# FFN up steps: the RMSNorm applied to h in place from the fifth step on, and another schedule of the ada units

### Which function is being tuned?

```python
def _swiglu(h, w_up, w_down):
    a, b = jnp.split(h @ w_up, 2, axis=-1)
    return (jax.nn.silu(a) * b) @ w_down
...
    mod = (jax.nn.silu(c) @ w_ada[l] + b_ada[l]).reshape(B, N_SUB, 3, D_MODEL)[:, :, :, None, :]

    def pre(t, i):
        return _rms_norm(t, g_norm[l, i]) * (1.0 + mod[:, i, 1]) + mod[:, i, 0]

    x = x + 0.5 * mod[:, 0, 2] * _swiglu(pre(x, 0), w_ff_up[l, 0], w_ff_down[l, 0])
    ...
    x = x + 0.5 * mod[:, 2, 2] * _swiglu(pre(x, 2), w_ff_up[l, 1], w_ff_down[l, 1])
```

### What does the change do?

From the up step i = 4 (`NORM_AT`) on, `h` holds the finished norm with shift, and the matmuls have 320 columns. DVE writes x times rstd to `normed` (a region that g_lo takes only later), four blocks after each of steps 0 and 1; ACT applies scale and shift there, four blocks after each of steps 1 and 2; then, behind step 2's work, ACT copies each block over `h_hi` as step 3's second half has read it, and DVE writes `h_lo`. Step 4 waits for each block. In steps 4 to 21 ACT takes the silu from PSUM and DVE multiplies it with the other half from PSUM. The ada units begin at step 4, with two in steps 6, 9, 12 and 15. The diff:

```diff
--- before.py
+++ after.py
@@ -73,8 +73,9 @@
 
 SUMMED = {(0, 0): (3, 4, 5, 6), (0, 1): (8, 9, 10, 11), (1, 0): (12, 13, 14, 15), (1, 1): (17,)}
 PAIR_STEPS = {2: (3, 6)}
-FIRST_SUM = 1
-SUM_STEPS = (10, 18, 25, 29)
+NORM_AT = 4
+UNIT_STEPS = sorted([*range(4, UP), *range(6, 18, 3)] + [*range(UP, UP + DOWN)] * 2)
+SUM_STEPS = (12, 18, 25, 29)
 AHEAD = 2
 
 
@@ -84,9 +85,7 @@
 
 def sums_at(l, f, i):
 
-    if i < FIRST_SUM:
-        return []
-    units = [i - FIRST_SUM] if i < UP else [UP - FIRST_SUM + 2 * (i - UP) + j for j in range(2)]
+    units = [u for u, at in enumerate(UNIT_STEPS) if at == i]
     return [divmod(u, 8) for u in units if u < 8 * len(SUMMED[l, f])]
 
 
@@ -110,7 +109,7 @@
     return [b // 4 for b in pairs_at(l, f, i) if b % 4 == 3 and i < UP + DOWN] + list(SUMMED[l, f][at:at + 1])
 
 
-SELECT_STEPS = {2: 10, 3: 18, 4: 25, 5: 29, 8: 18, 9: 20, 10: 27, 12: 18, 13: 25, 14: 29, 17: 12}
+SELECT_STEPS = {2: 10, 3: 18, 4: 25, 5: 29, 8: 18, 9: 20, 10: 27, 12: 18, 13: 25, 14: 29, 17: 14}
 
 
 def selects_at(l, f, i):
@@ -272,6 +271,7 @@
         g_hi = nc.alloc_sbuf_tensor_at("g_hi", [P, FB, TOK], F32R, offset=at)
         g_lo = nc.alloc_sbuf_tensor_at("g_lo", [P, FB, TOK], F32R, offset=at + FB * TOK * 4)
         after_g = at + 2 * FB * TOK * 4
+        normed = nc.alloc_sbuf_tensor_at("normed", [P, KB, TOK], F32, offset=at + (FB + 11) * TOK * 4)
         ada_raw = [nc.alloc_sbuf_tensor_at(f"ada_raw{s}", [P, 1024], F32, offset=after_g + 4096 * s) for s in range(RING)]
         at_rows = after_g + 4096 * RING
         ada_rows = nc.alloc_sbuf_tensor_at("ada_rows", [P, 256], F32, offset=at_rows)
@@ -344,6 +344,8 @@
         ada_used = sem("ada_used")
         unit_summed, pick_ready = sem("unit_summed"), sem("pick_ready")
         acc_cleared = sem("acc_cleared")
+        norm_scaled, norm_shifted = sem("norm_scaled"), sem("norm_shifted")
+        block_read, norm_hi, norm_lo = sem("block_read"), sem("norm_hi"), sem("norm_lo")
         rows_copied = sem("rows_copied")
         mod_turned = sem("mod_turned")
         mod_taken = sem("mod_taken")
@@ -745,19 +747,25 @@
             def up_step(l, s, j, between=None):
 
                 u = s % 2
+                f, i = (0, s) if s < S_UP2 else (1, s - S_UP2)
+                cols = TOKS if i < NORM_AT else TOK
                 banks(l, s, j)
 
                 def block(hf, k):
                     o = hf * W_STD + k * P
-                    return three(ps[:, 2 * u + hf, 0:TOKS], w_hi[u][:, o:o + P], w_lo[u][:, o:o + P],
-                                 h_hi[:, k, :], h_lo[:, k, :], k == 0, k == KB - 1)
+                    return three(ps[:, 2 * u + hf, 0:cols], w_hi[u][:, o:o + P], w_lo[u][:, o:o + P],
+                                 h_hi[:, k, 0:cols], h_lo[:, k, 0:cols], k == 0, k == KB - 1)
 
                 for hf in range(2):
                     if hf == 1 and between:
                         between()
                     half_ready(l, s, j, hf)
                     for k in range(KB):
+                        if i == NORM_AT and hf == 0:
+                            pe.wait_ge(norm_lo, (2 * l + f) * KB + k + 1)
                         mm = block(hf, k)
+                        if i == NORM_AT - 1 and hf == 1 and k < KB - 1:
+                            mm.then_inc(block_read, 1)
                 mm.then_inc(step_done, 1)
 
             def first_up_step(l, s, n, sq0):
@@ -1229,12 +1237,36 @@
 
             def silu_up(l, s, j, f, i):
 
-                n = l * 2 * FB + f * FB + i
-                act.wait_ge(a_ready, n + 1)
+                act.wait_ge(a_ready, (2 * l + f) * NORM_AT + i + 1)
                 for g, (a, b) in enumerate(GROUPS):
                     last = act.activation(t_buf[:, s % 2, a:b], t_buf[:, s % 2, a:b], ACT.Silu,
                                           bias=shift_w[:, s % 2, 0, g:g + 1])
                 last.then_inc(silu_ready, 1)
+
+            def silu_direct(l, s, f, i):
+
+                nn = l * (STEPS // 2) + s // 2
+                act.wait_ge(step_done, 2 * nn + s % 2 + 3)
+                act.wait_ge(gf_ready, l * 2 * FB + f * FB + i + 1)
+                act.activation(t_buf[:, s % 2, :], ps[:, 2 * (s % 2), 0:TOK], ACT.Silu).then_inc(silu_ready, 1)
+
+            def norm_shift(l, f, kb):
+
+                act.wait_ge(norm_scaled, (2 * l + f) * KB + kb + 1)
+                for g, (a, b) in enumerate(GROUPS):
+                    last = act.activation(normed[:, kb, a:b], normed[:, kb, a:b], ACT.Identity,
+                                          bias=mod_col(g, 2 * f, 0, kb), scale=mod_col(g, 2 * f, 1, kb))
+                last.then_inc(norm_shifted, 1)
+
+            def norm_head(l, f, s, kb):
+
+                nn = l * (STEPS // 2) + s // 2
+                if kb < KB - 1:
+                    act.wait_ge(block_read, (2 * l + f) * (KB - 1) + kb + 1)
+                else:
+                    act.wait_ge(step_done, 2 * nn + s % 2 + 3)
+                act.wait_ge(norm_shifted, (2 * l + f) * KB + kb + 1)
+                act.activation(h_hi[:, kb, 0:TOK], normed[:, kb, :], ACT.Copy).then_inc(norm_hi, 1)
 
             def square_down(l, f, m, j=0):
                 n = (l * 3 + 2 * f) * KB + m + 2 * j
@@ -1257,11 +1289,20 @@
 
             def ffn(l, f, s0):
                 for i in range(UP):
-                    silu_up(l, s0 + i, 0, f, i)
+                    if i < NORM_AT:
+                        silu_up(l, s0 + i, 0, f, i)
+                    else:
+                        silu_direct(l, s0 + i, f, i)
                     split(l, s0 + i + 2)
                     for group in done_at(l, f, i):
                         copy_rows(group)
                     g_head(l, f, i)
+                    if i in (NORM_AT - 3, NORM_AT - 2):
+                        for kb in range(4 * (i + 3 - NORM_AT), 4 * (i + 4 - NORM_AT)):
+                            norm_shift(l, f, kb)
+                    if i == NORM_AT - 2:
+                        for kb in range(KB):
+                            norm_head(l, f, s0 + NORM_AT - 1, kb)
                 if f == 0:
                     act.wait_ge(lam_sums, l + 1)
                     act.activation(lam_s[:, 2:4], lam_s[:, 0:2], ACT.Exp).then_inc(lam_exp, 1)
@@ -1579,6 +1620,23 @@
                                                     t_buf[:, u, a:b], ALU.add, ALU.mult)
                 last.then_inc(gf_ready, 1)
 
+            def gate_direct(l, s, f, i):
+
+                u, n = s % 2, l * 2 * FB + f * FB + i
+                dve.wait_ge(silu_ready, n + 1)
+                dve.tensor_tensor(f_buf[:, u, :], ps[:, 2 * u + 1, 0:TOK], t_buf[:, u, :], ALU.mult).then_inc(gf_ready, 1)
+                dve.drain().then_inc(banks_free, 1)
+
+            def norm_scale(kb):
+
+                dve.tensor_tensor(normed[:, kb, :], x[:, kb, :], rstd[:], ALU.mult).then_inc(norm_scaled, 1)
+
+            def norm_tail(l, f, kb):
+
+                dve.wait_ge(norm_shifted, (2 * l + f) * KB + kb + 1)
+                dve.wait_ge(norm_hi, (2 * l + f) * KB + kb + 1)
+                dve.tensor_tensor(h_lo[:, kb, 0:TOK], normed[:, kb, :], h_hi[:, kb, 0:TOK], ALU.subtract).then_inc(norm_lo, 1)
+
             def g_tail(l, f, i):
 
                 dve.wait_ge(gh_ready, l * 2 * FB + f * FB + i + 1)
@@ -1605,14 +1663,30 @@
             def ffn(l, f, s0):
                 scales = f == 1 and l < DEPTH - 1
                 for i in range(UP):
-                    gate_scaled(l, s0 + i, 0, f, i)
-                    for part, k in sums_at(l, f, i):
+                    if i < NORM_AT:
+                        gate_scaled(l, s0 + i, 0, f, i)
+                    units = sums_at(l, f, i)
+                    for part, k in units[:1]:
                         sum_unit(l, f, part, k, 0)
-                    gate_product(l, s0 + i, 0, f, i)
+                    if i < NORM_AT:
+                        gate_product(l, s0 + i, 0, f, i)
+                    else:
+                        gate_direct(l, s0 + i, f, i)
                     split(l, s0 + i + 2)
-                    for part, k in sums_at(l, f, i):
+                    for part, k in units[:1]:
                         sum_unit(l, f, part, k, 1)
+                    for part, k in units[1:]:
+                        dve.drain()
+                        for g in range(2):
+                            sum_unit(l, f, part, k, g)
+                        dve.drain()
+                    if i == NORM_AT - 2:
+                        for kb in range(KB):
+                            norm_tail(l, f, kb)
                     g_tail(l, f, i)
+                    if i in (NORM_AT - 4, NORM_AT - 3):
+                        for kb in range(4 * (i + 4 - NORM_AT), 4 * (i + 5 - NORM_AT)):
+                            norm_scale(kb)
                     for group in selects_at(l, f, i):
                         take(group)
                     if f == 0:
```

### What did one profiled run look like?

How to read it: one execution, slowest core, us unless ns; L and a number is a source line. 1 busy time by engine, 2 the same in 40 slices (tenths; PEclk the granted TensorE clock), 3 DMA queues, 4 the chain that set the end, 5 groups by cost and what they waited for, 6 DMA issues and landing times.

```text
span 1330.3 us, 22565 instructions
## 1 busy us (share of the span) xinstructions
PE 1305.1 (98%) x9019; PEld 1208.7 (91%) x9019; DVE 1025.2 (77%) x1670; ACT 570.8 (43%) x976; POOL 101.5 (8%) x87
## 2 busy tenths in 40 slices
PE   5999999999999999999999999999999999999998
PEld 3999999977678999999999999998677799999998
DVE  3598988867676998989969998986876788956542
ACT  5334344334545543434344443432454554434431
POOL 1000000102102200000110000011120220000000
PEclk9999999999999999999999999999999999999999
DMA  9987779736323676779756776985542347655751
GB/s 339 302 255 217 217 231 287 257 122 210 135 96 104 187 228 206 236 210 285 233 156 208 225 224 201 293 254 190 175 160 97 114 129 225 203 145 141 192 156 40
DMA packets 323319, 262.23 MB, mean 197 GB/s; under 512 B 8320, under 2 KB 288464, under 8 KB 322960
## 3 DMA queue, kind: packets, MB, share of 16 engines
q1 hardware_dynamic: 322128, 257.65, 63.3%
q0 software_dynamic: 1088, 3.15, 0.6%
HBM read 256.31 MB, written 4.46 MB: 196 GB/s over the span
## 4 chain that ended last, share of the span: by engine, by line
PE 94%; DVE 1%; DMA 1%; SPq 1%; POOL 1%; issue 0%; DVEq 0%; ACT 0%; ACTq 0%
PE ps L662 24%; PE ps L664 24%; PE ps L663 24%; PE ps L895 4%; PE ps L858 3%; PE ps L900 3%; PE ps L896 3%; PE ps L700 1%; DMA ada_raw<-in_w_ada 1%; PE ps L825 1%; PE ps L684 1%; PE ps L921 1%; PE ps L778 1%; PE ps L779 1%; PE ps L783 1%; PE ps L659 1%
## 5 line engine op out<-in xcount | busy, mean ns | idle before, releaser
L1478 DVE TENSOR_TENSOR w_lo<-raw,w_hi 128x1024 fp32r<-128x1024 f32 (+1 forms) x304 | 389.7, 1322 | 42.9 <-ACT w_hi L1170 41.0
L662 PE MATMUL ps<-h_hi,w_hi 128*128 128x322 f32 x1344 | 418.2, 311 | 0.0
L664 PE MATMUL ps<-h_hi,w_lo 128*128 128x322 f32 x1344 | 417.0, 310 | 0.0
L663 PE MATMUL ps<-h_lo,w_hi 128*128 128x322 f32 x1344 | 416.3, 310 | 0.0
L1170 ACT ACTIVATE w_hi<-raw 128x1024 fp32r<-128x1024 f32 (+1 forms) x304 | 324.5, 1115 | 198.1 <-PE ps L664 181.7
L662 PEld LDWEIGHTS ps<-h_hi,w_hi 128*128 128x128 f32 x1344 | 253.3, 188 | 3.9 <-DVE w_lo L1478 2.2
L663 PEld LDWEIGHTS ps<-h_lo,w_hi 128*128 128x128 f32 x1344 | 254.3, 189 | 0.0
L664 PEld LDWEIGHTS ps<-h_hi,w_lo 128*128 128x128 f32 x1344 | 252.5, 188 | 0.0
L1235 ACT ACTIVATE t_buf<-t_buf,shift_w 128x256 f32<-128x256 f32 (+1 forms) x176 | 65.9, 422 | 360.3 <-DVE t_buf L1569 360.3
L662 PE MATMUL ps<-g_hi,w_hi 128*128 128x320 f32 x704 | 217.9, 310 | 0.0
L664 PE MATMUL ps<-g_hi,w_lo 128*128 128x320 f32 x704 | 217.1, 308 | 0.0
(11 more groups left out here) (206 smaller groups left out, 1518.1 us busy)
## 6 DMA issues: line engine op xcount, KB each, us to landing
raw<-in_w_ff_up SPq DMA_DIRECT2D x176, 512.0 KB, 5.2
ada_raw<-in_w_ada SPq DMA_DIRECT2D x134, 512.0 KB, 6.3
raw<-in_w_ff_down SPq DMA_DIRECT2D x64, 704.0 KB, 6.4
raw<-in_w_in SPq DMA_DIRECT2D x48, 512.0 KB, 4.3
raw<-in_w_out SPq DMA_DIRECT2D x16, 512.0 KB, 3.9
first_raw<-in_w_ada SPq DMA_DIRECT2D x10, 512.0 KB, 9.5
tab<-in_tables SPq DMA_DIRECT2D x2, 1160.0 KB, 7.6
arena<-in_cache_k SPq DMA_DIRECT2D x2, 1024.0 KB, 6.8
```

The costliest lines, as they stand in the source:

```text
L662: pe.matmul(out, hi, mhi, start=start, stop=False)
L663: pe.matmul(out, hi, mlo, start=False, stop=False)
L664: return pe.matmul(out, lo, mhi, start=False, stop=stop)
L1478: dve.tensor_tensor(w_lo[s % 2][:, cols], raw[s % 2][:, cols], w_hi[s % 2][:, cols], ALU.subtract)\
```

### What were the times without the change?

| | |
|---|---|
| median of 3 runs | 1331.25 us (1330.1 to 1333.1) |
| profiled execution, its time | 1332.07 us |
| its span | 1330.3 us |
| PE busy | 1305.1 us (98%) |
| PEld (weight load) busy | 1208.7 us (91%) |
| DVE busy | 1025.2 us (77%) |
| ACT busy | 570.8 us (43%) |
| chain that ended last | PE 94% |

### What was predicted before the run?

The prediction took TensorE to bound the kernel. It set 4.8 us gained from the columns against about 4 us given back in the handover before step 4, and expected 1330.2 us, within 1326.0 to 1334.0.

### What happened to the run time?

Slower: a run takes 0.56% more time than it did.

The changed kernel takes 1338.24 us (median of 6 runs, 1337.13 to 1342.81), the kernel before beside it 1330.77 us (6 runs). The ratio is 1.0056, 95% interval [1.0045, 1.0066]: slower by about 7.5 us.

A forecast was written before the change was run, and what follows sets the result against it.

The forecast's parts named there:

- TensorE bounds the kernel, work taken off DVE and ACT gives nothing: Whole kernel: the chain of waits is 94% PE; DVE and ACT instructions that disappear already hide behind TensorE, gaining nothing.
- The columns give back 4.8 us: Up steps from step 4: 320 columns for 322 save 1.4 ns on each of 48 matmuls, 72 steps, about 4.8 us.
- 3 us of gain in that case: Up steps from step 4: the columns' gain if part of the 1.4 ns is not due to the columns.
- The handover costs a stall in all FFNs but the first: Before step 4: h_lo ready near 475.5, TensorE done about 474.1, a 1.4 us stall; ada matmuls hide the first FFN's.
- The chain: Second FFN: DVE takes up step 0 at 454.90, shifts end at 474.5, first copy takes 0.46 us, h_lo near 475.5.
- The weights of step 5 are in time, the doubled units use slack only: After the handover: step 5's weights are just in time; two ada units in a step use slack, not TensorE's time.
- The strongest way to the other side: Every handover costs 2.5 us and step 5 waits for its weights too: 1335 us; slower by over 0.2% had chance 0.20.

### Why was the prediction wrong?

It said 1330.2 us, within 1326.0 to 1334.0; measured were 1338.24 us, ratio 1.0056 [1.0045, 1.0066]. The main cause of the loss is the handover before step 4, where ACT and DVE overwrite `h`, the input of the up steps, with the finished norm: TensorE waits for it, and step 3 grows by 1.98, 1.84 and 1.98 us in the second, third and fourth FFN, 5.8 us together; after some of these waits TensorE restarts at the lower clock, which costs about 1.5 us each time. With the copies over `h_hi` one step later, and no kind of work taken out, the kernel took 1330.70 us, ratio 0.9997 [0.9987, 1.0007]. The largest part of the 8.0 us by which the forecast missed is another: a gain of 4.8 us that did not come.

- **TensorE bounds the kernel, work taken off DVE and ACT gives nothing: right.** DVE lost 49 us of busy time without any gain (ACT got 16.5 us more). It does make room, though, for the doubled ada units (DVE's sums for later modulation vectors, two in some steps): with their new schedule alone, and the norm where it was, the kernel took 1340.83 us.
- **The columns give back 4.8 us: wrong, and this is the step that failed first.** It compared matmuls of 322 columns on `h` with matmuls of 320 columns on `g`, the input of the down steps, and put the whole difference of 1.4 ns on the columns. But `h` and `g` also lie in rows of 1288 and 1280 bytes, and the change left the rows of `h` as they were. With 320 columns in those rows the distance stayed at 148.1 ns and a step at 7.11 us; with 322 columns put back into the changed kernel a step still took 7.11 us. Gain: 0. Only with the rows of the normed `h` packed to 1280 bytes did the steps fall, to 6.93 us. The prediction allowed that a part of the difference had another cause (3 us of gain in that case); it was all of it.
- **The handover costs a stall in all FFNs but the first: right in place and in cause, too small in size.** The chain was foreseen: DVE late out of step 0, the norm's products behind each step, ACT's silu, weights, g and four blocks of shifts, and only then the first copy. The first FFN lost nothing, as predicted. Forecast were 1.4 us a stall, measured 1.84 to 1.98. Counted from DVE's take-up of step 0 the first copy was expected 19.6 us later and came at 20.0: the four blocks of shifts took 3.40 us, 0.85 us a block, where 0.65 had been put in from a pair of silus, whose row shows 0.75 us; the work in front of the shifts ended 0.3 us earlier than forecast. About 0.2 us more lies between the copy and the first matmul. With those shifts cut to 1.25 us the stalls were gone; with the copies merely moved ahead of the shifts the wait went into step 4, since ACT's work was the same (1342.36 us, ratio 1.0081 [1.0058, 1.0104]).
- **Nothing was put down for the clock: missed.** After the stall in the second FFN of the profiled run the granted clock was 0.61 and 0.54 in two stretches of 2 us (0.50 is the lower level, 1.2 GHz), and step 4 took 8.68 us for 7.11. In the five profiled kernels that have these stalls in step 3, 6 of the 10 in the second and fourth FFN were followed by a step 4 of 8.6 to 8.7 us with a granted clock down to 0.50, and none of the 5 in the third, where the stall is the shortest (1.68 us of idle time in the changed kernel, against 1.83 and 1.82). Such a restart is not bound to this place: of the 30 waits of TensorE over 1.2 us that the fourteen profiles show behind the first up step, 8 were followed by the lower clock. The Trainium skill, "TensorE: Matmul & The Clock Gate", section "HAM oscillation — how this bites in real kernels", tells of a kernel whose matmuls restart at the low clock after each wait for a DMA, of about 3 to 5 us; this trace agrees in kind, but behind a shorter wait, for DVE, with 1.83 us of idle time, and not behind each.
- **The weights of step 5 are in time, the doubled units use slack only: right.** Steps 5 to 9 stayed at 7.11 us in the second to fourth FFN.

The sum therefore was not 4.8 gained less 4 lost, but 0 gained less 5.8, and 1.5 to 1.6 us more for each slow restart. That is 7.3 to 7.4 us with the one restart that the profiled execution shows behind these stalls; the medians lie 7.5 apart. How many restarts the other five executions had is not shown. (The prediction's own terms, 1331.25 less 4.8 and three stalls of 1.4, give 1330.7 and not 1330.2.) The strongest way to the other side that was named (2.5 us a handover and a late step 5, 1335 us) had the right place, but as its sum shows it still counted the columns' gain: three handovers of 2.5 us alone would make 1338.8.

### What carries over to other kernels?

Before a distance measured in one loop is promised to another, everything that differs between their operands has to be named: here the start of the rows differed as well as the number of columns, and the gain hung on both. Where an operand is rewritten between two steps of the bounding engine, add up the whole queue of the engine that rewrites it, in its own order; moving an instruction forward in that queue moves the wait, while a step of distance removes it. A stall of 2 us can cost 3.5 when the matmuls restart at the lower clock, as in the second FFN of the profiled run.

### What did the runs show that was not expected?

The distance of two matmuls of 320 columns is not one number: 148.1 ns with rows of `h` 1288 bytes apart, 146.7 in the down steps (rows of `g`, 1280 bytes apart), and with rows of the normed `h` 1280 bytes apart 147.4 or 144.4, with changes from one to the other where something came between the matmuls (a stall, matmuls for ada, one further matmul), and in either direction. 322 columns took 148.1, 148.3 and 149.4 ns with rows 1288, 1312 and 1280 bytes apart. Why was not found.

The Trainium skill, "TensorE: Matmul & The Clock Gate", section "Wait — 56ns, not 53.3ns?", gives the distance of bf16 matmuls at the full clock as the columns at 2.4 GHz and about 2.5 ns; that would be 135.8 ns for 320 columns, an estimate from that page. No run here comes to it with these float32 operands, for which weights are loaded before each matmul (188 ns each, beside the matmuls); the closest is 144.4 ns.

A version that is faster than both kernels came out of it: the norm one step later, packed rows and one further matmul in step 6, 1322.10 us, ratio 0.9933 [0.9919, 0.9946] to the kernel before.
